# A decoder layer's first-norm statistics in column halves, and attention's normalization dealt out differently

## The diff under test

The statistics of the second tile of each first norm go through the `pair_` helpers (64 columns for each sum) where they went through the `stats_` helpers. Attention's normalization is taken in pairs: ScalarE's part and VectorE's part are placed separately, among the last attention steps, the last bands, and the first two gate units of the first half. The evictions of pooling groups 2 and 3 of the first half go to VectorE. A product of `f2_unit` is emitted as two groups, the last chunk by itself. The second norm's leftover statistics begin three steps later in the next stage, and in the closing group one unit later.

```diff
@@ -673,7 +673,7 @@
                 def f2(no=no, do=do, q=q):
                     k.op(DVE, lambda: nc.vector.tensor_tensor(attT[:, hp, q * 512:(q + 1) * 512], aT1.A(no, [[1, 512]]), aT1.A(do, [[1, 512]]), ALU.mult),
                          reads=aT1.R(no, 512) + aT1.R(do, 512), writes=[r_attT[hp][q]])
-                out += [f, f2]
+                out.append((f, f2))
             return out
 
         def att_all(fills):
@@ -730,7 +730,7 @@
                 units.append(u)
             return units
 
-        def p1_band_units(pg_, hf):
+        def p1_band_units(pg_, hf, eng=None):
             wpool = POOL_W[pg_]
             ui = pg_ % 2
             units = []
@@ -754,7 +754,7 @@
                                 mm(s_ * 128, 16, tau - 1, 1, False, True)
                         k.group(fns, reads=[aU[ui], r_uh[pg_], r_bands], writes=[ps_reg[bk]])
                         regs = aT2.R(pc * 1024 + tq * 512, 512)
-                        copy_evac(k.evac_eng(), aT2.A(pc * 1024 + tq * 512, [[1, 512]]), psum[bk][:, :], 1.0 / wpool, [ps_reg[bk]], regs)
+                        copy_evac(eng or k.evac_eng(), aT2.A(pc * 1024 + tq * 512, [[1, 512]]), psum[bk][:, :], 1.0 / wpool, [ps_reg[bk]], regs)
                         if hf == 0 and tq == 0:
                             k.op(DVE, lambda: nc.vector.tensor_tensor(
                                 aT2.A(pc * 1024, [[1, 16]]), psum[bk][:, 0:16], corr_t[:, pg_, :], ALU.mult),
@@ -1051,7 +1051,12 @@
                     if tt == 1 and mi == 1:
                         wfree(so)
                     y_step(bk, 0, m, b, tt * 512)
-                    stats_feed((b, 1, tt), m, tt * 512, 512)
+                    if tt == 0:
+                        stats_feed((b, 1, 0), m, 0, 512)
+                    else:
+                        while m < 2 and feed["q"] and len(feed["q"]) > 1 - m:
+                            stats_pe()
+                        pair_feed((b, 1, 1), m, 512)
                 return u
             return [[mk(tt, m) for m in range(KC)] for tt in range(2)]
 
@@ -1093,8 +1098,10 @@
             def u():
                 sd, mi = slots[m // 2], m % 2
                 bk = new_bank()
-                mm_group(bk, (0, w), [(wv(sd, kf, mi * 128, 128), actT_ap(kf, c0, w)) for kf in range(nf)],
-                         reads=[r_w[sd]] + [r_ for kf in range(nf) for r_ in actT_regs(kf, c0, w)])
+                for k0, k1 in ((0, nf - 1), (nf - 1, nf)):
+                    k.group([lambda kf=kf: nc.tensor.matmul(
+                        psum[bk][:, 0:w], wv(sd, kf, mi * 128, 128), actT_ap(kf, c0, w), start=(kf == 0), stop=(kf == nf - 1)) for kf in range(k0, k1)],
+                        reads=[r_w[sd]] + [r_ for kf in range(k0, k1) for r_ in actT_regs(kf, c0, w)], writes=[ps_reg[bk]], inc=(k1 == nf))
                 if free:
                     wfree(sd)
                 y_step(bk, 1, m, b, c0, w)
@@ -1134,10 +1141,14 @@
             last = b == NB - 1 and hf == 1
             if hf == 1:
                 run(p1_units(1), bg, 1)
+            d1 = d1_units(b, hf)
+            if hf == 0:
+                run(d1[:2], bg, 2)
+                d1 = d1[2:]
             while bg:
                 bg.pop(0)()
             x_loads(b, hf)
-            run(d1_units(b, hf))
+            run(d1)
             da, db = d2_units(b)
             ca, cb = ln1_steps(b, 0), ln1_steps(b, 1)
             run(da)
@@ -1153,8 +1164,8 @@
                 st = {("need", c): 4 for c in range(nf // 2)}
                 if fgi == 0:
                     f1_block(b, f0, (0, 1, 2), 0, st, {
-                        3: ca + [stats_flush],
-                        5: [lambda: ln_moments((b, 1, 1), 1), lambda: ln_rstd((b, 1, 1), 1)]})
+                        3: ca + [pair_flush],
+                        5: [lambda: pair_moments((b, 1, 1), 1), lambda: pair_rstd((b, 1, 1), 1)]})
                     run([f1_unit(b, f0, 3 + i, 0, st) for i in range(3)], cb, 4)
                     f1_block(b, f0, (0, 1, 2), 1, st, {3: cb})
                     bg = x1
@@ -1191,7 +1202,7 @@
                                 bg.pop(0)()
             if last:
                 return closing_group(b, t0, bg)
-            return [lambda: None, pair_flush, lambda: pair_moments((b, 2, 1), 1), lambda: pair_rstd((b, 2, 1), 1)] + bg + ln2_steps(b, t0, 512, 512, 1)
+            return [lambda: None] * 4 + [pair_flush, lambda: pair_moments((b, 2, 1), 1), lambda: pair_rstd((b, 2, 1), 1)] + bg + ln2_steps(b, t0, 512, 512, 1)
 
         def closing_loads(f0):
             def mk(q, src):
@@ -1215,12 +1226,13 @@
                 pair_feed((b, 2, 0), m, 0)
             units = [f1_unit(b, f0, fl, 1, st) for fl in range(nf)]
             units[0]()
+            units[1]()
             pair_flush()
             pair_moments((b, 2, 0), 0)
-            units[1]()
+            units[2]()
             pair_rstd((b, 2, 0), 0)
             bg = ln2_steps(b, t0, 0, 512, 0)
-            for u in units[2:]:
+            for u in units[3:]:
                 u()
                 bg.pop(0)()
                 bg.pop(0)()
@@ -1230,7 +1242,7 @@
                     f2_unit(b, nf, m, c0, slots, False, 256)()
                     stats_feed((b, 2, 1 + q), m, c0, 256)
                     if q == 0:
-                        if bg:
+                        for _ in range(min(len(bg), 1 + m % 2)):
                             bg.pop(0)()
                     else:
                         if m == 1:
@@ -1296,16 +1308,20 @@
                     merged += extra[len(extra) * i // 8:len(extra) * (i + 1) // 8]
                 fills += spread(merged, 4)
             pj = [p1_proj_units(g, 0) for g in range(4)]
-            bd = [p1_band_units(g, 0) for g in range(4)]
+            bd = [p1_band_units(g, 0, DVE if g > 1 else None) for g in range(4)]
             nu = norm_units(0)
             last = spread(pj[0] + pj[1] + bd[0] + pj[2] + bd[1] + pj[3], 6)
             for i in range(4):
-                last[2 + i] = last[2 + i] + nu[2 * i:2 * i + 2]
+                last[2 + i].append(nu[i][0])
+                if i < 3:
+                    last[3 + i].append(nu[i][1])
             att_all(fills + last)
             if b == 0:
                 emit_derived2()
-            bg = norm_units(1)
-            run(bd[2] + bd[3], bg, 1)
+            n1 = norm_units(1)
+            tail = bd[2] + bd[3]
+            run(tail, [n1[0][0], nu[3][1], n1[1][0], n1[0][1], n1[1][1]], 1)
+            bg = [n1[2][0], n1[3][0], n1[2][1], n1[3][1]]
             bg = half_body(b, 0, bg)
             return half_body(b, 1, bg)
```

## What the kernel has to compute

```python
# x: (16, 2048, 1024), per sequence; sh*, sc*, g* from the conditioning c
h = x * (1.0 + sc1) + sh1
q, k, v, pool_in, ga, gb = split(h @ w_in)
# branch A: three groups of dilated windows, summed and divided by the summed denominators
att = sum(mix_w * outs)                    # (S, 256)
branch_a = att @ w_branch_att
# branch B: four trailing means (2, 4, 8, 16 positions) minus the token, a linear map for each
branch_b = (grouped_pool(pool_in) * pool_scale) @ w_branch_pool
merged = sigmoid(ga) * branch_a + sigmoid(gb) * branch_b
x = layer_norm(ALPHA * x + g1 * (merged @ w_out), ln1_g, ln1_b)        # the first norm
h2 = x * (1.0 + sc2) + sh2
ffn = (silu(h2 @ w_gate) * (h2 @ w_up)) @ w_down                       # 2816 wide
x = layer_norm(ALPHA * x + g2 * ffn, ln2_g, ln2_b)                     # the second norm
# layer_norm: over the 1024 channels, with mean and variance in float32
```

## Baseline

| what | value |
|---|---|
| time, median of 3 runs | 2000.44 us |
| the profiled execution: its own time | 2002.36 us |
| the profiled execution: span of its slowest core (cores 1997.6 to 2001.3) | 2001.3 us |
| TensorE matmul busy | 1898.3 us (95%), 11644 instructions |
| TensorE weight load busy | 994.4 us (50%) |
| VectorE busy | 886.8 us (44%) |
| ScalarE busy | 799.0 us (40%) |
| GpSimd busy | 139.9 us (7%) |
| granted TensorE clock, mean over the span | 0.992 to 0.993 on all cores |
| chain that ended last, by engine | PE 89%, ACT 3%, issue 3%, DVE 3%, DMA 2% |

### One profiled run, no edit

The page is one execution under the profiler, slowest core; times in us unless marked ns, Lnnn a source line. Parts: engine busy times, 40 slices in busy tenths (PEclk is TensorE's granted clock), DMA queues, the critical chain, the costliest instruction groups (busy, mean ns, idle before and its releaser), DMA issues.

```text
span 2001.3 us, 33285 instructions; the slowest of 8 cores (1997.6 to 2001.3 us)
## 1 busy us (share of the span) xinstructions
PE 1898.3 (95%) x11644; PEld 994.4 (50%) x11824; DVE 886.8 (44%) x1438; ACT 799.0 (40%) x1391; POOL 139.9 (7%) x268
## 2 busy tenths in 40 slices
PE   0999989999999999999999999999999999999996
PEld 0666754444446544444455675444444564444444
DVE  0446553552324635524266655345332363552326
ACT  0565442651017426410276644256101642651046
POOL 1100000000000000000000000000000000001000
PEclk9999999999999999999999999999999999999998
DMA  9967453444444736557452124444544484449302
GB/s 195 227 115 128 96 137 64 74 65 74 84 77 89 204 64 116 85 116 159 73 112 58 27 50 110 82 66 67 88 75 73 85 197 88 75 66 155 64 1 85
DMA packets 60113, 193.48 MB, mean 97 GB/s; under 512 B 6960, under 2 KB 9008, under 8 KB 58672
## 3 DMA queue, kind: packets, MB, share of 16 engines
q0 software_dynamic: 38016, 136.20, 40.0%
q1 hardware_dynamic: 21936, 55.14, 8.8%
HBM read 300.24 MB, written 18.87 MB: 159 GB/s over the span
## 4 chain that ended last, share of the span: by engine, by line
PE 89%; ACT 3%; issue 3%; DVE 3%; DMA 2%; DVEq 0%; POOL 0%; ACTq 0%; SPq 0%; POOLq 0%
PE ps L379 80%; PE ps L1122 3%; PE ps L631 2%; PE ps L834 1%; DMA T<-xT 1%; PE ps L1126 1%; PE ps L601 1%; DMA wring<-w_ada 1%; DVE T L920 1%; DVE T L1036 1%; PE ps L746 1%; PE ps L887 0%; DVE T L926 0%; PE ps L422 0%; DVE T L660 0%
## 5 line engine op out<-in xcount | busy, mean ns | idle before, releaser
L379 PE MATMUL ps<-T,wring 128*128 128x512 bf16 (+1 forms) x4584 | 1013.8, 376 | 9.0 <-DVE T L1083 2.3
L379 PEld LDWEIGHTS ps<-T,wring 128*128 128x128 bf16 x4672 | 455.3, 98 | 546.2 <-issue 14.4
L379 PE MATMUL ps<-hT,wring 128*128 128x512 bf16 x1730 | 399.7, 381 | 25.2 <-ACT hT L475 14.5
L1082 ACT ACTIVATE sg_t<-ps 128x512 f32<-128x512 f32 x176 | 104.0, 596 | 538.0 <-PE ps L379 532.1
L1083 DVE TENSOR_TENSOR T<-ps,sg_t 128x512 bf16<-128x512 f32 x176 | 121.0, 691 | 413.5 <-PE ps L379 377.6
L1036 DVE SCALAR_TENSOR_TENSOR T<-ps,GA,T 128x512 f32<-128x512 f32 (+1 forms) x264 | 193.8, 734 | 208.2 <-PE ps L379 202.2
L379 PEld LDWEIGHTS ps<-hT,wring 128*128 128x128 bf16 x1792 | 172.5, 98 | 224.9 <-issue 28.7
L379 PE MATMUL ps<-wring,hT 128*128 128x256 bf16 x1792 | 208.4, 278 | 4.9 <-DVE T L660 4.1
L379 PEld LDWEIGHTS ps<-wring,hT 128*128 128x128 bf16 x1792 | 184.0, 109 | 28.7 <-issue 6.4
L620 ACT ACTIVATE T<-T 128x256 bf16<-128x256 f32 (+1 forms) x232 | 107.3, 478 | 85.6 <-DVE T L615 81.6
L1013 ACT ACTIVATE sg_t<-ps 128x512 f32<-128x512 f32 x64 | 38.2, 597 | 184.3 <-PE ps L379 184.2
(11 more groups left out here) (103 smaller groups left out, 1241.1 us busy)
## 6 DMA issues: line engine op xcount, KB each, us to landing
wring<-w_gate POOLq DMA_DIRECT2D x40, 512.0 KB, 6.4
wring<-w_up POOLq DMA_DIRECT2D x40, 512.0 KB, 7.0
T<-xT SPq DMA_DIRECT2D x32, 512.0 KB, 7.9
wring<-w_down POOLq DMA_DIRECT2D x32, 512.0 KB, 7.2
T<-xT SPq DMA_DIRECT2D x14, 1024.0 KB, 11.3
outT<-T SPq DMA_DIRECT2D x56, 256.0 KB, 4.2
wring<-w_ada POOLq DMA_DIRECT2D x24, 512.0 KB, 11.8
wring<-w_pi POOLq DMA_DIRECT2D x16, 512.0 KB, 5.5
```

The lines of the kernel that those rows point to most:

```text
L379: fns = [lambda lhsT=lhsT, rhs=rhs, i=i: nc.tensor.matmul(psum[bank][:, cols[0]:cols[1]], lhsT, rhs, start=(i == 0), stop=(i == n - 1)) fo ...
L1082: k.op(ACT, lambda: nc.scalar.activation(sg_t[:, si, :], psum[bg][:, :], AF.Silu), reads=[ps_reg[bg]], writes=[r_sg[si]])
```

## Forecast, written ahead of the run

TensorE, busy for 95% of the span, was taken to set the time, so only its columns and gaps counted. 5.4 + 4 + 3 + 2 = 14.4 us, from 2000.4 to 1986 us, between 1980 and 1993 us.

## On the chip

The edit hardly moved the run time (-0.39%).

The changed kernel takes 0.9961 of the time before, 95% interval [0.9942, 0.998]: 1993.49 and 1993.69 us against a median of 2000.88 us, by these medians 7.3 us faster. Executions in which one die ran at a lower clock are left out of all ratios here.

What follows compares the result with a forecast made beforehand.

Steps and rivals of the forecast that it cites:

- column halves: First norm's statistics: halved products overlap, a tile of eight blocks falls from 3.4 to about 2.1 us; four tiles, 5.4 us.
- later visits of the second norm's statistics: Second norm's last statistics, visited three steps later, lose most of their 5.1 us of waits for ScalarE: 4 us.
- normalization dealt out, before the first gates: Ln and Exp dealt over the bands and first two gate units take most of 3.8 us of waits: 3 us.
- closing group: Last activated chunk in a group of its own takes most of the 2.3 us at the two turns: 2 us.
- waits behind VectorE's accumulations: TensorE's 4.1 us of waits there may shrink or grow; counted as nothing.
- The added 64-partition copies and exponentials on ScalarE: Two added copies and exponentials come some microseconds before VectorE wants them; priced at nothing.
- the strongest to the other side: VectorE's eight late band evictions and later visits' pushed norm work bring some 18 us of waits: 2004 us; slower, chance 0.03.

Runs made afterwards that it cites:

- one visit less: The changed kernel with three empty steps, not four, ahead of the second norm's leftover statistics; ratio 0.9955 [0.994, 0.9969] to the kernel before the change.

## Review

### Why the gain was half of what was forecast

The forecast was 14.4 us, to 1986 us; by the medians the kernel became 7.3 us faster. The main cause is that 12 us of new waits appeared behind the 20 us that the change took away (read on core 3, the slowest of the profiled execution). They appeared where ScalarE and VectorE had little or nothing to spare before: in the output projection ScalarE's square was ready 0.4 us ahead of its product (387.10 against 387.47 us), and TensorE already waited 0.23 us at each second half's gates, 0.51 us at the second sequence's scores and 4.19 us in all at the first halves' gates.

The step that failed is the sum: it added up what goes and priced what comes at nothing, for ScalarE's part in the column halves, for the later visits and for the moved normalization and evictions. Term by term, in us gained on core 3:

| term | forecast | measured |
|---|---|---|
| column halves | 5.4 | 5.4 - 3.7 = 1.7 |
| later visits of the second norm's statistics | 4 | 6.8 - 5.6 = 1.2 |
| normalization dealt out, before the first gates | 3 | -1.3 |
| closing group | 2 | 4.0 - 1.4 = 2.6 |
| waits behind VectorE's accumulations | 0 | 4.1 |
| sum | 14.4 | 8.3 |

- *The column halves free 5.4 us of TensorE.* Right as a count: six of these products hold TensorE 0.77 us where six full-width ones hold it 1.30, and a tile falls from 3.45 to 2.1 us. The Trainium skill, in "TensorEngine Tiling (Array Packing)", section "Theoretical Speedup", gives up to twice the speed for a dimension of 64; this trace shows 1.7 times (1.30 / 0.77). As time it was wrong: putting the full-width products back alone cost only 1.8 us. With them a row block took TensorE 2.16 us (1.73 of output projection and 0.43 of statistics); with halves it takes 1.99 us on the mean. ScalarE has fallen behind at the first tile's statistics (3.3 us from one block's square to the next block's copy, 1.28 of them a table load), needs 1.94 us a block from there, and so hardly catches up. The halved products then waited for ScalarE four times, 0.82 to 1.16 us, 3.7 us in all. With ScalarE's copy for the mean left out these waits went and the kernel became 3.8 us faster, which shows ScalarE as the cause.
- *The added 64-partition copies and exponentials on ScalarE cost nothing.* No row shows that they cost anything; but the step looked only at the added instructions and not at the copies and squares already there. Those had been hidden behind TensorE's wider products, and the change slowed them: the halved helper's square waits for its copy, 0.70 us from one to the other where it was 0.51, which makes up an estimated 0.5 us of the 1.16 us wait. Pricing ScalarE at nothing is the step that failed for the columns: 3.7 us of waits stand in its place.
- *The later visits of the second norm's leftover statistics save 4 us.* The waits named did go, and wholly, 6.8 us with a third place. But with three more empty steps the leftover norm steps ran on into the next stage: the second halves' gates waited 3.6 us more and the second sequence's scores 2.0 us more. With the visits alone put back, 7.2 us of old waits returned and 5.5 us of new ones went; the kernel lost 1.2 us by its ratio, less than the runs can tell from nothing, and that is about what the visits were worth. The forecast had priced the work that they push into the next stage at nothing. The 3.6 us come of the rhythm: with one visit less VectorE's evictions were 1.80 us apart and not 1.99, and the waits fell to 0.2 us.
- *Dealing out the normalization saves 3 of 3.8 us before the first gates.* Wrong: the waits there rose from 4.19 to 5.49 us on core 3. The waits view of the slowest core before named ScalarE's exponential as the releaser, and the forecast took that for the cause; on core 3 the same view names a band's correction on VectorE for the like wait (2.32 us). What the gates' stage needs are free banks and the last bands, and both come from the bands' evictions; the change put eight of these per sequence on VectorE. With them dealt to both engines again the waits were 2.93 us in all, 2.6 us less, and the kernel was 3.8 us faster.
- *The 4.1 us behind VectorE's accumulations were counted as nothing.* They are all gone, also with the bands' evictions dealt to both engines, so they don't hang on that part. Before, VectorE waited 1.85 us for ScalarE's exponential at a product of the normalization, with the accumulations queued behind it; with exponential and product placed apart it doesn't. This is read from the traces and not tested by itself. For the forecast these 4.1 us are luck: without them the kernel would have gained about 4 us (an estimate, 8.3 less 4.1). Taken with them, dealing out the normalization and the evictions gained 2.8 us, near the 3 us of its term, but not where the forecast had it.
- *The last chunk in a group of its own saves 2 us in the closing group.* Right: 2.31 us of waits became 0.25 us. A wait of 1.74 us that the forecast didn't count went too, and 1.2 us came back as waits of the closing statistics. No run tests this part by itself; the same change also visits the closing group's statistics one unit later.

The way that the forecast named as the strongest to the other side, new waits from VectorE's evictions and from work that the later visits push into the next stage, did happen, but with about 7 us where 18 us would have been needed.

### What to carry to other kernels

When the busiest engine is sped up inside a stage, compare its new pace with that of the other engines there, row block by row block: what was hidden by 0.2 us becomes the next wait. When leftover work is visited later, follow its last step into the next stage and ask what the first product there reads. A releaser named by a waits view is the last signal of an engine, not the reason; look at what the waiting product reads. When two instructions write parts of one buffer, see that they are recorded as writing those parts and not all of it, or the second waits for the first.

### What the runs showed of the hardware

Cores that run the same program with nearly the same waits can end microseconds apart, in large part by the granted clock. From the changed kernel, stretches of core 2 and core 3 (busy times, then TensorE's granted clock, DMA share, GB/s):

```profile
core 2: us, PE busy (x) PEld busy (x) DVE busy (x) ACT busy (x) POOL busy (x), PEclk, DMA share, GB/s
1040.00:1060.00 20.00, 16.97 (x138) 9.85 (x138) 16.14 (x27) 13.80 (x24) 0.53 (x1) 1.00 0.50 137
1190.00:1200.00 10.00, 7.96 (x89) 6.08 (x89) 8.25 (x16) 5.37 (x13) 0.15 (x1) 0.83 0.34 54
```

```profile
core 3: us, PE busy (x) PEld busy (x) DVE busy (x) ACT busy (x) POOL busy (x), PEclk, DMA share, GB/s
1040.00:1060.00 20.00, 17.29 (x126) 8.76 (x124) 14.79 (x25) 12.89 (x22) 0.53 (x1) 0.91 0.46 119
1190.00:1200.00 10.00, 8.01 (x78) 5.54 (x76) 8.15 (x16) 5.40 (x13) 0.04 (x1) 0.68 0.29 54
```

Both cores waited 2.51 us for the scores in the first stretch. Behind it core 3 ran at the lower level, 1.2 GHz, for a while (from 1050 to 1052 us its granted clock was 0.54): the next sixteen products took 5.17 us there and 3.61 us on core 2. By the clock an estimated 1.8 us were lost (0.09 of 20); in the second stretch core 3 lost an estimated 1.5 us more than core 2 (0.15 of 10), and from 1223 to 1233 us, behind a wait of 2.00 us that both had, its clock was 0.83 beside 1.00, another 1.7 us. Core 2 had been 1.7 us behind at the scores' wait; the spans are 1992.4 and 1989.6 us. In the kernel with one visit less, six cores with a mean clock of 0.995 ended at 1985.5 to 1987.0 us, and two with 0.992 at 1990.2 and 1991.1 us and set the time. The Trainium skill says in "TensorE: Matmul & The Clock Gate", Part 1, that the window over which activity is watched runs freely and isn't tied to the kernel's start; that the clock fell behind like waits on one core and not on the other agrees with it, but no run here tells it from other reasons.
